# Early row steps of a two-block transformer kernel moved into the last tiles' walk, ahead of the other tokens' update

**Trace summary.** How to read it: one execution, slowest core, us unless ns; L and a number is a source line. 1 busy time by engine, 2 the same in 40 slices (tenths; PEclk the granted TensorE clock), 3 DMA queues, 4 the chain that set the end, 5 groups by cost and what they waited for, 6 DMA issues and landing times.

```text
span 2545.3 us, 37790 instructions
## 1 busy us (share of the span) xinstructions
PE 2500.2 (98%) x13202; PEld 2067.2 (81%) x13202; DVE 1844.7 (72%) x2315; ACT 1297.2 (51%) x1843; POOL 158.2 (6%) x283
## 2 busy tenths in 40 slices
PE   7999999999999999999999999999999999999999
PEld 5877887787888888887878787887888888888887
DVE  4359898778988879887765666557688866676565
ACT  3368765544444445566433333335665655565454
POOL 0012000322200000000000000000000000000000
PEclk9999999999999999999999999999999999999999
DMA  9999787699987878886555555555588866656554
GB/s 398 416 334 371 265 308 267 222 338 328 333 286 244 284 254 300 284 314 208 197 165 171 167 171 171 170 166 177 159 286 284 264 197 189 189 169 204 194 192 166
DMA packets 220496, 623.93 MB, mean 245 GB/s; under 512 B 21060, under 2 KB 26468, under 8 KB 209120
## 3 DMA queue, kind: packets, MB, share of 16 engines
q1 hardware_dynamic: 205664, 554.76, 64.3%
q0 software_dynamic: 13904, 64.87, 7.1%
q10 hardware_dynamic: 816, 2.83, 0.3%
HBM read 616.57 MB, written 5.80 MB: 245 GB/s over the span
## 4 chain that ended last, share of the span: by engine, by line
PE 77%; DMA 10%; DVE 7%; ACT 3%; issue 2%; SPq 0%; POOL 0%; DVEq 0%; ACTq 0%
PE ps L2534 13%; PE ps L2474 10%; PE ps L2476 10%; PE ps L2475 10%; PE ps L2536 6%; PE ps L2951 6%; PE ps L2953 5%; PE ps L2952 5%; DMA raw<-in_w_down 3%; DVE w_lo L1554 2%; PE ps L2509 2%; PE ps L2513 2%; PE ps L2511 2%; DMA ada<-in_ada_w 2%; DMA raw<-in_w_in_tiles 1%
## 5 line engine op out<-in xcount | busy, mean ns | idle before, releaser
L1554 DVE TENSOR_TENSOR w_lo<-raw,w_hi 128x1024 fp32r<-128x1024 f32 x758 | 922.4, 1224 | 488.3 <-ACT w_hi L842 486.7
L842 ACT ACTIVATE w_hi<-raw 128x1024 fp32r<-128x1024 f32 x758 | 800.0, 1058 | 877.6 <-PE ps L2476 356.4
L2534 PE MATMUL ps<-h_both,w_hi 128*128 128x512 f32 (+1 forms) x1392 | 485.3, 395 | 1.8 <-DVE h_both L1658 0.8
L2474 PE MATMUL ps<-w_hi,h_both 128*128 128x512 f32 x1152 | 460.6, 400 | 6.7 <-DVE h_both L1658 4.3
L2476 PE MATMUL ps<-w_hi,h_both 128*128 128x512 f32 x1152 | 449.0, 390 | 0.0
L2475 PE MATMUL ps<-w_lo,h_both 128*128 128x512 f32 x1152 | 448.5, 389 | 0.0
L2536 PE MATMUL ps<-h_both,w_lo 128*128 128x256 f32 (+1 forms) x1392 | 386.6, 278 | 0.0
L2534 PEld LDWEIGHTS ps<-h_both,w_hi 128*128 128x128 f32 x1392 | 261.3, 188 | 65.0 <-DVE h_both L1658 1.4
L1574 DVE SCALAR_TENSOR_TENSOR acc<-ada,cact,acc 128x1024 f32<-128x1024 f32 x224 | 288.5, 1288 | 7.8 <-DMA ada<-in_ada_w 3.7
L2951 PE MATMUL ps<-w_hi,f_hi 128*128 128x512 f32 x680 | 265.3, 390 | 1.0 <-DVE z_up L2350 0.5
L2474 PEld LDWEIGHTS ps<-w_hi,h_both 128*128 128x128 f32 x1152 | 216.4, 188 | 61.5 <-issue 9.6
(11 more groups left out here) (306 smaller groups left out, 3090.6 us busy)
## 6 DMA issues: line engine op xcount, KB each, us to landing
ada<-in_w_ada SPq DMA_DIRECT2D x192, 512.0 KB, 4.3
raw<-in_ffn_w_up SPq DMA_DIRECT2D x160, 512.0 KB, 4.5
raw<-in_na_w_qkv SPq DMA_DIRECT2D x96, 512.0 KB, 4.8
raw<-in_w_gate SPq DMA_DIRECT2D x88, 512.0 KB, 5.2
raw<-in_w_up SPq DMA_DIRECT2D x88, 512.0 KB, 4.9
raw<-in_w_down SPq DMA_DIRECT2D x87, 512.0 KB, 5.4
raw<-in_ffn_w_down SPq DMA_DIRECT2D x86, 512.0 KB, 4.5
raw<-in_w_in_tiles SPq DMA_DIRECT2D x80, 512.0 KB, 8.3
```

The costliest lines, as they stand in the source:

```text
L842: act.activation(w_hi[:, s, :], raw[:, s, :], ACT.Copy).then_inc(hi_ready, 1)
L1554: dve.tensor_tensor(w_lo[:, s, :], raw[:, s, :], w_hi[:, s, :].bitcast(F32), ALU.subtract).then_inc(lo_ready, 1)
L2474: pe.matmul(o, hi_[:, k, a], wh, start=(k == 0), stop=False)
L2534: pe.matmul(ps[:, 4 * part + g, :].rearrange("p (a n) -> p a n", a=2)[:, :, n], w_hi[:, s, a], h_both[:, :, k, n], start=(k == 0 and ts[-1 ...
```

**Old kernel.**

| | us |
|---|---|
| median of 3 runs | 2550.97 |
| lowest and highest run | 2545.97, 2553.4 |
| the profiled execution's own time | 2546.96 |
| its span | 2545.3 |
| TensorE busy in it | 2500.2 (98%) |
| VectorE busy | 1844.7 (72%) |
| ScalarE busy | 1297.2 (51%) |
| out turn: walk of t = 0 ends, next product runs | about 434 to 475 |
| down turn | about 1180 to 1216 |

**Reference program.**

```
h = rms_norm(x, mix_pre_g) * (1 + sc1) + sh1
y = hybrid_mixer(h, w_in, ..., w_out)
x = x + g1 * rms_norm(y, mix_post_g)
h = rms_norm(x, ffn_pre_g) * (1 + sc2) + sh2
y = (silu(h @ w_gate) * (h @ w_up)) @ w_down
x = x + g2 * rms_norm(y, ffn_post_g)
...
h = modulate(rms_norm_2(x, norm_mix_g_2), sh1, sc1)
y = neighbourhood_attention(h, ...)
x = x + g1 * y
x = x + g2 * conv_ffn(modulate(rms_norm_2(x, ...), sh2, sc2), ...)
```

**Modification.** The instructions stay the same; their order on three engines changes, at both turns alike.

- TensorE: row steps 0, 1 and 2 stand behind steps 4, 5 and 6 of the walk. Before, row steps 0 and 1 stood behind steps 5 and 6, and row step 2 behind the whole walk. Tile 3 of t = 1 now follows tile 2, ahead of row steps 3 and 4.
- ScalarE: `rows(2)` follows `rows(1)`, ahead of t = 0's `y_part` and `y_stat`; `hi(Tend, 3)` and, at the out turn, `scaled_half` of t = 1 stand behind them.
- VectorE: `rows(1)` and `rows(2)` follow `rows(0)`; `lo(Tend, 2)` stands behind them. `lo(Tend, 3)` stays behind t = 0's update.

```
 ScalarE, out_turn (down_turn the same, without scaled_half)
                 rows(0)
-                hi(Tend, 3, RING)
                 rows(1)
-                scaled_half(n + 1, 2, 1)
+                rows(2)
                 y_part(phase, 0, Tend)
                 y_stat(n + 2, phase, 0, Tend)
-                rows(2)
+                hi(Tend, 3, RING)
+                scaled_half(n + 1, 2, 1)
                 x_first(phase, 0)
 VectorE, out_turn and down_turn
                 rows(0)
+                rows(1)
+                rows(2)
                 lo(Tend, 2)
-                rows(1)
                 y_gated(phase, 0, 0, bufs[1])
                 y_gated(phase, 0, 1, bufs[1])
                 r = rows_rstd(n + 2)
                 part(0, 0, r, bufs)
                 part(0, 1, r, bufs)
-                rows(2)
                 lo(Tend, 3)
 TensorE, out_turn (down_turn the same)
-                more(2)
                 tile(0, (1,))
                 tile(1, (1,))
                 tile(2, (1,))
+                tile(3, (1,))
                 more(3)
                 more(4)
-                tile(3, (1,))
                 more(5)
 TensorE, first_rows (later_rows the same, with M["lat"] and 4)
-                if step == LAST - 3:
-                    rows(M["x2"], 0, ROWS_TURN, 2)
-                if step == LAST - 2:
-                    rows(M["x2"], 1, ROWS_TURN, 2)
+                if step in (LAST - 4, LAST - 3, LAST - 2):
+                    rows(M["x2"], step - LAST + 4, ROWS_TURN, 2)
```

More of the change, by code:

```diff
@@ L3118, in later_rows @@
             def later_rows(step):
[L3120 to L3123, removed]
+                if step in (LAST - 4, LAST - 3, LAST - 2):
+                    rows(M["lat"], step - LAST + 4, ROWS_TURN, 4)
             K = FF1 // P
```

**Estimate beforehand.** TensorE, busy 98%, was taken to bound the kernel; 0.9 us (out turn) + 2.0 (down turn) + 1.6 (clock) = +4.5 us on the median 2550.97 gave 2555.5 us, with 0.85 chance of staying within 0.3% (2543.3 to 2558.6).

**Outcome.** The edit hardly moved the run time (+0.22%).

| | kernel before | changed kernel |
|---|---|---|
| median, us | 2548.34 (22 runs) | 2554.08 (22 runs) |
| lowest and highest run, us | 2545.91, 2553.54 | 2549.50, 2559.47 |
| ratio to before | | 1.0022, 95% interval 1.0016 to 1.0029 |
| the profiled execution's span, us | 2545.3 | 2552.0 |

The changed kernel is 0.22% or 5.7 us slower, inside the 0.3% that the prediction called no change, and clear of zero by its interval. With 22 runs the median of before is 2548.34, and no longer 2550.97 of three.

The account below looks back on a forecast made before the run.

Parts of the forecast that it names:

- What bounds the kernel: Whole kernel: TensorE, busy 98%; nothing behind a turn swallows a shift, so turn losses reach the end one for one.
- The walk costs nothing: Both turns: row steps one place earlier add no wait at the out turn, about 0.05 us at the down turn.
- What is late next: Out turn: `lo` of tile 3 makes TensorE wait 3.78 us instead of 3.13, then 0.7 us for the bank.
- The out turn's order: Out turn: tile 0 of t = 0 starts at 459.40 instead of 458.48, +0.9 us.
- The down turn: Down turn: 2.9 us idle for x ahead of the small products; tile 0 of t = 0 +2.0 us later.
- The clock: Behind the 3.8 and 2.9 us stalls: one low-clock stretch counted for both together, +1.6 us.
- rival B: Both turns: 1.2 GHz behind both stalls, +6.1 us (2557.1), or three stretches, +7.7 (2558.7); chance 0.20.
- B's sign: Profile after: PEclk under 1.00 behind 455 or 1199.
- third stretch: Behind the 0.7 us waits: low clock once more, +7.7 us in all, slower by over 0.3% from there on.
- A: Both turns: `lo` of tile 3 and `between()` become TensorE's waits; 2553.9, or 2555.5 us with a low stretch; chance 0.55.
- The sum: Whole kernel: 2.9 + 1.6 = +4.5 us, on the median 2555.5 us, 0.18% more.
- by it alone both stalls would count: Both turns: under the skill's rule alone each stall brings half-rate matmuls, for a sum of +6.1 us.

Follow-up runs that it names:

- filled run: Changed kernel with matmuls of no use in TensorE's idle time, 14 at the out turn and 11 at the down turn; 1.0014 of the kernel before.
- down turn alone: The change made at the down turn only, the out turn left as in the kernel before; 1.0011 of the kernel before.
- tile 3 back: Changed kernel with TensorE's row steps 3 and 4 ahead of tile 3 again; 1.0021 of the kernel before.
- the interleaved order again: Repeat, both turns: against the changed kernel, row step 2 behind the walk, its split inside t = 0's update, `lo` 2 and 3 in VectorE's gaps; 0.9990 of before.

**Why the prediction was right, point by point.**

- **What bounds the kernel** held: the turns are 6.5 us longer and the span 6.7, with one low stretch elsewhere in each profile. There was no slack behind a turn.
- **The walk costs nothing** held at the out turn: row step 0 did not wait, and the next product started 6.63 us behind the diagonal (6.74 before). At the down turn row step 0 started 0.05 us behind the diagonal's end, as forecast, but the next product started 6.40 us behind the diagonal and not 6.10. That stayed without effect on TensorE only because it then waited for x.
- **What is late next** held by place and by size. The wait for `lo` of tile 3 was to be 3.78 us and was 3.55; the one for x 2.9 and was 2.75; the bank's 0.7 and was 0.5. The out turn's order was to cost 0.9 us and cost 0.97 (filled run).
- **The down turn** was sized too small: 2.0 forecast, 2.4 measured. No step failed alone. In the profile of the down turn alone, row step 2 started 4.09 us behind the diagonal where 3.97 was worked out, and that carried through the first half of x to the small products (0.14 us late). From them to row step 3 it was 3.86 us and not 3.73, and from there to tile 0 it was 2.49 and not 2.32. A part of this is restarts behind a wait, which the sum left out: row step 0, behind its wait, took 0.47 us where row step 1 took 0.36, and row step 5 took 0.89 where 0.81 was counted.
- **The clock** is the term that was mis-sized: one stretch of 1.6 us was counted for both stalls, and in the profiled run both came, 1.5 and 1.6. So of rival B, to which the prediction gave a chance of 0.20, the first part is what happened in this profile, low clock behind both long stalls, which was also B's sign; its third stretch, behind the short wait for the bank, did not, and with it the point from which it would have been slower by over 0.3%. The measured ratio (+4.1 to +7.4 us by its interval) tells A's 4.5 and B's 6.1 not apart. Some of B's price should be missing from it, since the kernel before pays now and then too: in one of the profiles its own 3.13 us were followed by low clock. The mean granted clock over the runs was 0.9961 in the changed kernel and 0.9971 to 0.9975 in three sets of before. One minus that, times 2550 us, is an estimate of what the clock takes: 10.0 us against 6.3 to 7.4, a difference of 2.5 to 3.6.
- **The sum**: 3.4 us of order and about 3 of clock make 6, beside a measured 5.7; the forecast was 2.9 + 1.6 = 4.5. The 2554.08 lies 1.4 us from the 2555.5 forecast, but partly by luck, for the forecast stood on a median of before that was 2.6 us high.
- **The rule of the Trainium skill** that was weighed ("TensorE: Matmul & The Clock Gate", section "HAM oscillation") says that a pause lowers the clock and that half of the low time is lost. Both stalls of the profiled run bear it out (1.7 us of full clock lacking at each, 1.5 and 1.6 us lost), and the filled run shows that the pause is the cause. The prediction's "by it alone both stalls would count" goes further than that section, whose pauses are longer than the second stall. Here the measurement decides: 2.75 us was followed by low clock in the changed kernel's profile, and 2.76 us in another kernel's was not.

**What to carry to other kernels.**

When a wait is taken away by moving work ahead, look for what that work was moved ahead of: here the update of the other half, whose end sets the end of the turn, added to x 1.6 us later (out) and 3.0 us later (down). Work that had been early enough became the new waits: the `lo` of tile 3 at the out turn, the small products at the down turn. Put short steps into the gaps that the engine already has between dependent steps, and keep the longest chain free of them; done so at the out turn, moving row steps 0 and 1 earlier gave 0.14% instead of costing. A longer idle stretch of TensorE has a second price, paid behind it at half clock; matmuls of no use in the gap show how much that is.

**What was not expected.**

The same 3.13 us wait in the same order was followed by full clock in one profile and by 0.50 in another, so a single profile does not tell whether a stall of this length pays. Behind waits of 2.35 and 1.62 us it did not fall in the profile looked at. Behind 2.75 and 2.74 us it fell in two profiles (the changed kernel, and tile 3 back) and not behind 2.76 in a third (the down turn alone). Behind 3.55 us and more it always fell, in three profiles.

Nor does the length of one wait decide. Away from the two turns the clock also fell behind shorter ones: at the end of the out product behind 2.08 us, 2.04 us (down turn alone) and 1.54 and 0.73 us close together (the interleaved order again), and at the end of the down product behind 1.01 and 0.51 us in that same profile. In the changed kernel 1.21 and 0.65 us at the end of the out product had no such effect. Leaving out the start and the two turns' own waits, the eleven profiles have none, one or two such stretches each, lacking 1.7 us of full clock apiece, and the start itself lacks 3.4 us in eight of them and 5.1 in three. So much of the 7 us between runs of the kernel before can come from such stretches; how often each occurs in runs without a profile is not known.
